# First three tiles loaded together by pairs of channel blocks, channels outside and tiles inside on TensorE, token rows moved later, 17 warm-up matmuls

## The diff under test

Weights come in parts of one or two channel blocks, and the first three tiles come as four transfers of two channel blocks of all three tiles (`first_t`, 384 KB each), laid in the first three raw buffers as [pair, tile, 256]. ScalarE and VectorE split such a part with one instruction each (128x768). TensorE runs channel blocks in order, with the three tiles inside. The loads of token rows and their squares go to later jobs (`ROW_AT`), the first from the start to the job of tile 4. ScalarE runs a small copy at the start, ahead of its first wait for data. There are 17 warm-up matmuls for 13. What isn't shown below are the added semaphores, the arguments and the transposed `w_kif`.

```diff
-WARM_UP = 13
+WARM_UP = 17
 FIRST_TILES = 3
-HALF_KB = KB // 2
-
-FIRST_PARTS = [("w", 0), ("a", 0), ("w", 1), ("w", 2), ("a", 1), ("w", 3), ("a", 2), ("b", 0), ("w", 4), ("w", 5), ("w", 6), ("w", 7),
-               ("b", 1), ("b", 2)]
+
+XQ = 4
+FIRST_PARTS = [("w", 0, 1), ("x", 0), ("w", 1, 2), ("w", 2, 4), ("x", 1), ("w", 4, 6), ("x", 2), ("w", 6, 8), ("x", 3)]
+ROW_AT = [2, 3, 4, 5, 6, 7, 8, 9, 9, 10, 11, 12, 12, 13]
...
+        XF = RAW[:, 0:FIRST_TILES, :].rearrange("p t n -> p (t n)").rearrange("p (q t n) -> p q t n", q=XQ, t=FIRST_TILES)
...
-                for part, i in FIRST_PARTS:
+                for part, i, *end in FIRST_PARTS:
                     if part == "w":
-                        sp.dma_start(WKR[:, i, :], w_kif[i]).then_inc(wk_in[i], 16)
-                    elif part == "a":
-                        sp.dma_start(RAW[:, i, 0:HALF_KB * P], tiles_t[i, :, 0:HALF_KB * P]).then_inc(half_in[i], 16)
+                        sp.dma_start(WKR[:, i:end[0], :], w_kif[:, i:end[0], :]).then_inc(wk_in[i], 16)
                     else:
-                        sp.dma_start(RAW[:, i, HALF_KB * P:], tiles_t[i, :, HALF_KB * P:]).then_inc(raw_in[i], 16)
+                        sp.dma_start(XF[:, i, :, :], first_t[:, i, :, :]).then_inc(first_in[i], 16)
                 load(FIRST_TILES)
                 sp.dma_start(QK[:, :, :], x_own).then_inc(xo_in, 16)
-                load_rows(0)
-                load_rows(1)
                 for j in range(4, NJ):
                     if j == V0:
                         sp.wait_ge(used, C0)
@@ -304,8 +301,9 @@
                         sp.wait_ge(qw_set, NOWN)
                         sp.dma_start(QK[:, :, :], x_own).then_inc(xr_in, 16)
                     load(j)
-                    if 2 <= j - 2 < NPRE:
-                        load_rows(j - 2)
+                    for i in range(NPRE):
+                        if ROW_AT[i] == j - 2:
+                            load_rows(i)
...
-                    act.wait_ge(raw_in[j % NR], 16 * (j // NR + 1))
+                    act.wait_ge(raw_in[j % NR], 16 * (j // NR + (j % NR == FIRST_TILES)))
...
+                act.wait_ge(warm_set, 1)
+                nc.scalar.activation(JUNK[:, 0:1], ones[:, 0:1], ACT.Copy)
                 act.wait_ge(const_in, 16)
-                for part, i in FIRST_PARTS:
+                for part, i, *end in FIRST_PARTS:
                     if part == "w":
-                        wk_high(i)
-                    elif part == "a":
-                        act.wait_ge(half_in[i], 16)
-                        nc.scalar.activation(WH[:, i, 0:HALF_KB], operand(i)[:, 0:HALF_KB], ACT.Copy).then_inc(half_hi, 1)
+                        for k in range(i, end[0]):
+                            wk_high(k, i)
                     else:
-                        act.wait_ge(raw_in[i], 16)
-                        nc.scalar.activation(WH[:, i, HALF_KB:], operand(i)[:, HALF_KB:], ACT.Copy).then_inc(hi_set, 1)
+                        act.wait_ge(first_in[i], 16)
+                        ks = slice(2 * i, 2 * i + 2)
+                        high = nc.scalar.activation(WH[:, 0:FIRST_TILES, ks], XF[:, i, :, :].rearrange("p t (k n) -> p t k n", k=2), ACT.Copy)
+                        high.then_inc(first_hi, 1)
                 nc.scalar.activation(GWH[:, :, :], WKR[:, :, NH * DQK:], ACT.Copy).then_inc(gw_hi, 1)
                 for j in range(NJ):
                     hi(j + AHEAD)
                     if 0 <= j + 2 - C0 < NPRE:
                         key_high(j + 2 - C0)
-                    if j < NPRE:
-                        square_rows(j)
+                    for i in range(NPRE):
+                        if ROW_AT[i] == j:
+                            square_rows(i)
...
-                        wk_low(i)
-                    elif part == "a":
-                        dve.wait_ge(half_hi, i + 1)
-                        nc.vector.tensor_tensor(WL[:, i, 0:HALF_KB], operand(i)[:, 0:HALF_KB], WH[:, i, 0:HALF_KB].bitcast(F32),
-                                                ALU.subtract).then_inc(half_lo, 1)
+                        for k in range(i, end[0]):
+                            wk_low(k)
                     else:
-                        dve.wait_ge(hi_set, i + 1)
-                        nc.vector.tensor_tensor(WL[:, i, HALF_KB:], operand(i)[:, HALF_KB:], WH[:, i, HALF_KB:].bitcast(F32),
-                                                ALU.subtract).then_inc(lo_set, 1)
+                        dve.wait_ge(first_hi, i + 1)
+                        ks = slice(2 * i, 2 * i + 2)
+                        low = nc.vector.tensor_tensor(WL[:, 0:FIRST_TILES, ks], XF[:, i, :, :].rearrange("p t (k n) -> p t k n", k=2),
+                                                      WH[:, 0:FIRST_TILES, ks].bitcast(F32), ALU.subtract)
+                        low.then_inc(first_lo, 1)
+                dve.wait_ge(first_lo, XQ)
+                dve.sem_inc(lo_set, FIRST_TILES)
...
-                    for j, ks in ((0, (0, 1, 2)), (1, (0, 1, 2)), (0, (3,)), (1, (3,)), (2, (0, 1, 2, 3)),
-                                  (0, (4, 5, 6, 7)), (1, (4, 5, 6, 7)), (2, (4, 5, 6, 7))):
-                        pe.wait_ge(half_lo if ks[0] < HALF_KB else lo_set, j + 1)
-                        for k in ks:
-                            pe.wait_ge(wk_lo, k + 1)
+                    for k in range(KB):
+                        pe.wait_ge(first_lo, k // 2 + 1)
+                        pe.wait_ge(wk_lo, k + 1)
+                        for j in range(FIRST_TILES):
                             last = keys(j, k)
                             if k == KB - 1:
                                 last.then_inc(used, 1)
...
-            blocks=blocks, w_kif=w_kif, tiles_r=tiles,
-            tiles_t=np.ascontiguousarray(tiles.reshape(NPRE, P, KB, P).transpose(0, 3, 2, 1)).reshape(NPRE, P, D),
+            blocks=blocks, w_kif=w_kif, tiles_r=tiles, tiles_t=turned,
+            first_t=np.ascontiguousarray(turned[0:FIRST_TILES].reshape(FIRST_TILES, P, XQ, 2 * P).transpose(1, 2, 0, 3)),
```

More of the change, by code:

```diff
@@ L94 @@
 AHEAD = NHL - 1
-assert V0 % 2 == 0
+assert V0 % 2 == 0 and len(ROW_AT) == NPRE
 SMALL = dict(norm=KB, head_norm=KB, final=KB, conv=CW * KB, b_if=2 * NH, m=NH, n=NH, conv_state=2 * KB,
@@ L134, in link, with build @@
         self.eng.wait_ge(self.sem, self.n)
-def build(nc, blocks, w_kif, tiles_t, tiles_r, x_own, small_in, state_c, y_out, ys_out, c_out, m_out, conv_out, cs_out, ns_out, ms_out):
+def build(nc, blocks, w_kif, first_t, tiles_t, tiles_r, x_own, small_in, state_c, y_out, ys_out, c_out, m_out, conv_out, cs_out, ns_out, ms_out):
     top, first = ExitStack(), ExitStack()
@@ L239, in build @@
         gw_hi, gw_lo, og_mm, gt_set = sem("gate_w_hi"), sem("gate_w_lo"), sem("own_gates_mm"), sem("own_gates_rows")
-        half_in = [sem(f"half_in{j}") for j in range(FIRST_TILES)]
-        half_hi, half_lo = sem("half_hi"), sem("half_lo")
+        first_in = [sem(f"first_in{j}") for j in range(XQ)]
+        first_hi, first_lo = sem("first_hi"), sem("first_lo")
         z_done, warm_set, rx_log, y_scaled, yr_set, y_last, ymean_set, y_turned, yact_set, ytail_set = (
@@ L389, in hi, with wk_high @@
                     nc.scalar.activation(WH[:, j % NHL], operand(j), ACT.Copy, scale=scale).then_inc(hi_set, 1)
-                def wk_high(k):
-                    act.wait_ge(wk_in[k], 16)
+                def wk_high(k, part):
+                    act.wait_ge(wk_in[part], 16)
                     nc.scalar.activation(WKH[:, k, :], WKR[:, k, :], ACT.Copy, scale=small("norm", k)).then_inc(wk_hi, 1)
@@ L568, in lo @@
                         return
-                    dve.wait_ge(hi_set, j + 1)
+                    dve.wait_ge(hi_set, j + 1 - FIRST_TILES)
                     high = WH[:, j % NHL].bitcast(F32)
@@ L862, in _ @@
                 dve.wait_ge(const_in, 16)
-                for part, i in FIRST_PARTS:
+                for part, i, *end in FIRST_PARTS:
                     if part == "w":
-                        wk_low(i)
-                    elif part == "a":
-                        dve.wait_ge(half_hi, i + 1)
-                        nc.vector.tensor_tensor(WL[:, i, 0:HALF_KB], operand(i)[:, 0:HALF_KB], WH[:, i, 0:HALF_KB].bitcast(F32),
-                                                ALU.subtract).then_inc(half_lo, 1)
-                    else:
-                        dve.wait_ge(hi_set, i + 1)
-                        nc.vector.tensor_tensor(WL[:, i, HALF_KB:], operand(i)[:, HALF_KB:], WH[:, i, HALF_KB:].bitcast(F32),
-                                                ALU.subtract).then_inc(lo_set, 1)
+                        for k in range(i, end[0]):
+                            wk_low(k)
+                    else:
+                        dve.wait_ge(first_hi, i + 1)
[5 more added lines that the diff above has]
+                dve.sem_inc(lo_set, FIRST_TILES)
                 dve.wait_ge(gw_hi, 1)
@@ L1183, in out @@
```

(10 more changed lines are left out.)

## The program it belongs to

```python
def layer(x, C0, n0, m0, conv0, ...):        # x: 2048 prompt tokens x 1024, and 8 sample tokens
    xn = rmsnorm(x, norm_w)
    proj = xn @ w_in                         # 1024 x 10248
    q, k, v, i_pre, f_pre, o_pre, z_m, b_g, c_g, x_c, z_c, g_m, g_c = split(proj)
    h, C1, n1, m1 = mlstm_chunkwise(q, k, v, i_pre + b_i, log_sigmoid(f_pre + b_f), C0, n0, m0)
    y_m = (headnorm(h) * sigmoid(o_pre) * silu(z_m)) @ w_proj_m
    y_c = (silu(z_c) * b_g * short_conv(c_g * x_c, conv0, conv_w)) @ w_proj_c
    out = x + (sigmoid(g_m) * y_m + sigmoid(g_c) * y_c) @ w_out
    return out, C1, n1, m1, conv1            # all float32
```

## The kernel as it stood

| | |
|---|---|
| time, median of 3 | 523.6 us |
| time of the profiled execution | 523.64 us |
| its span, slowest core (3) | 521.9 us |
| spans of the 8 cores | 520.4 to 521.9 us |
| PE (TensorE matmuls) busy | 509.6 us, 98% |
| DVE (VectorE) busy | 296.4 us, 57% |
| ACT (ScalarE) busy | 233.9 us, 45% |
| PE share of the chain that ended last | 96% |
| mean granted TensorE clock, cores | 0.989 to 0.992 |

### Its profile

One profiled execution on the slowest core, in us unless ns is written; L12 is line 12 of the kernel. 1 busy time (PEld: TensorE's weight loads), 2 busy tenths in 40 slices (PEclk: granted clock), 3 DMA queues, 4 the chain that ended last, 5 costly groups with the idle time before them and its releaser, 6 DMA issues.

```text
span 521.9 us, 10597 instructions; the slowest of 8 cores (520.4 to 521.9 us)
## 1 busy us (share of the span) xinstructions
PE 509.6 (98%) x3853; PEld 490.3 (94%) x3853; DVE 296.4 (57%) x495; ACT 233.9 (45%) x377; POOL 47.3 (9%) x45
## 2 busy tenths in 40 slices
PE   6999999999999999999999999999999999999994
PEld 6999999999998888889999999999999999999994
DVE  2625643355899454361347666876678455657642
ACT  4556563344452322353443546435554445434541
POOL 2240000100045212000000000000000000000031
PEclk8999999999999999999999999999999999999998
DMA  8977666354354333223255444555455455575452
GB/s 206 318 250 237 212 199 206 111 165 137 123 195 133 110 122 119 83 82 114 90 154 191 141 162 148 177 163 161 140 184 155 149 182 185 179 244 175 151 123 81
DMA packets 24390, 84.23 MB, mean 161 GB/s; under 512 B 3092, under 2 KB 3220, under 8 KB 24084
## 3 DMA queue, kind: packets, MB, share of 16 engines
q1 hardware_dynamic: 24196, 83.03, 50.0%
q10 hardware_dynamic: 144, 0.52, 0.3%
HBM read 81.42 MB, written 2.12 MB: 160 GB/s over the span
## 4 chain that ended last, share of the span: by engine, by line
PE 96%; DMA 1%; DVE 0%; ACT 0%; issue 0%; SPq 0%; POOL 0%; DVEq 0%; ACTq 0%; POOLq 0%
PE bank L958 57%; PE bank L922 16%; PE bank L946 15%; PE bank L970 2%; DMA k_prefix<-w_kif 1%; PE bank L1060 1%; PE bank L1059 1%; PE bank L1058 1%; PE bank L995 1%; PE bank L1031 0%; PE bank L1040 0%; PE bank L1064 0%; PE bank L1106 0%; PE bank L1071 0%; PE bank L1077 0%
## 5 line engine op out<-in xcount | busy, mean ns | idle before, releaser
L575 DVE TENSOR_TENSOR operand_lo<-operand_raw,operand_hi 128x1024 fp32r<-128x1024 f32 x115 | 140.8, 1224 | 118.9 <-ACT operand_hi L389 115.0
L958 PE MATMUL bank<-xn_hi,operand_hi 128*128 128x258 f32 (+1 forms) x640 | 183.7, 287 | 0.0
L958 PE MATMUL bank<-xn_hi,operand_lo 128*128 128x258 f32 (+1 forms) x640 | 180.9, 283 | 0.0
L958 PE MATMUL bank<-xn_lo,operand_hi 128*128 128x258 f32 (+1 forms) x640 | 180.1, 281 | 0.0
L389 ACT ACTIVATE operand_hi<-operand_raw 128x1024 fp32r<-128x1024 f32 x115 | 121.1, 1054 | 48.1 <-PE bank L958 25.5
L958 PEld LDWEIGHTS bank<-xn_hi,operand_hi 128*128 128x128 f32 x640 | 120.5, 188 | 0.8 <-issue 0.2
L958 PEld LDWEIGHTS bank<-xn_lo,operand_hi 128*128 128x128 f32 x640 | 120.6, 188 | 0.3
L958 PEld LDWEIGHTS bank<-xn_hi,operand_lo 128*128 128x128 f32 x640 | 120.1, 188 | 0.0
L922 PE MATMUL bank<-wk_hi,operand_hi 128*128 128x260 f32 x224 | 65.0, 290 | 2.9 <-DVE operand_lo L868 2.7
L922 PE MATMUL bank<-wk_hi,operand_lo 128*128 128x260 f32 x224 | 64.4, 288 | 0.0
L922 PE MATMUL bank<-wk_lo,operand_hi 128*128 128x260 f32 x224 | 64.4, 287 | 0.0
(11 more groups left out here) (254 smaller groups left out, 580.7 us busy)
## 6 DMA issues: line engine op xcount, KB each, us to landing
operand_raw<-blocks SPq DMA_DIRECT2D x104, 512.0 KB, 3.6
token_rows<-tiles_r SPq DMA_DIRECT2D x14, 512.0 KB, 4.9
operand_raw<-tiles_r SPq DMA_DIRECT2D x14, 512.0 KB, 3.8
operand_raw<-tiles_t SPq DMA_DIRECT2D x11, 512.0 KB, 6.0
k_prefix<-w_kif SPq DMA_DIRECT2D x8, 260.0 KB, 8.2
q_and_k<-x_own SPq DMA_DIRECT2D x2, 1040.0 KB, 10.0
operand_raw<-tiles_t SPq DMA_DIRECT2D x6, 256.0 KB, 8.4
c_out<-C_state SPq DMA_DIRECT2D x1, 514.0 KB
```

The costliest lines, as they stand in the source:

```text
L575: ins = nc.vector.tensor_tensor(WL[:, j % NHL], operand(j), high, ALU.subtract)
L958: last = nc.tensor.matmul(row_of(b, n), w[:, s, k, :], x[:, k, c0:c0 + n], start=(k == 0 and m == 0), stop=(k == KB - 1 and m == 2))
```

## Timing with the edit

New time over old: 1.0123, so slower.

The changed kernel takes 530.2 us (median of 4 runs, 529.1 to 530.99) against 523.5 us before: 1.0123 times as long, 95% interval 1.011 to 1.0136. It is slower by 6.7 us.

What follows compares the result with a forecast made beforehand. TensorE was taken as the bound, so only losses at the start could come back: 1.0 (later start) - 3.4 (clock) - 0.2 (wait) = -2.6 us, near 521.0 us. Predicted 521.2 us, range 520.4 to 524.2.

Steps and rivals of the forecast that it cites:

- Token rows moved later stay off TensorE's path and count zero: Loads and squares of token rows in later jobs: claimed to lie off TensorE's path, sized at zero.
- the clock at the start: Start of TensorE's work: some 6.8 us at 1.2 GHz lose half, 3.4 us, all regained if the clock stays full.
- a wait of 0.2 us: TensorE's wait for the low weights, the other loss at the start: 0.2 us, counted as regained.
- the later start: Larger first operand part, 384 KB for 256, and longer split: real work starts 1.0 us later, near 10.1 us.
- supply: Early operand parts: 36 matmuls take about 4 us, the next pair's 904 KB about 3 us, so TensorE no longer stalls.
- the kept clock: After the start gap: clock stays full, for -2.6 us; held a little likelier than both cases of a drop together.
- The chain from ScalarE's first part to the first matmul: At the start: 768 columns to split instead of 512 lengthen its 1.68 us by at most half, estimated 0.5 us.
- The first real matmul: TensorE's start of real work: forecast near 10.1 us instead of 9.14 us.
- The warm-up: TensorE's start: four more matmuls add 0.9 us and move its end to 7.3 us.
- the gap behind it: TensorE idle between warm-up and real work: stays near 2.8 us but is entered later, with steady work following.
- The strongest way to no gain: At the start: the gap drops the clock just the same, the later start eats the gain, 523.9 us; no separate chance.

## Looking back

### Why the prediction was wrong

The forecast was 521.2 us, faster; the kernel takes 530.2 us, slower by 1.23% (1.1% to 1.36%), far outside the range of 520.4 to 524.2.

**Main cause of the outcome: the token rows moved later, through the order of SyncE's issues.** Token rows are the second loading of the first 14 tiles, for their sums of squares. Each such load waits for a free row buffer, that is for ScalarE's square of the row tile two before it, and the weight loads stand behind it in program order. In the new list of jobs for the rows, jobs 9 and 12 have two each. (A job is one operand that TensorE multiplies.) The operand loads of jobs 12, 13, 15 and 16 are thereby released one job ahead of their use instead of two. On the slowest core the weights of job 16 went out 0.8 us before ScalarE wanted them, instead of 14.6 us. ScalarE stood idle for them for 5.99 us, and VectorE, which makes the rest of each split operand, was late in turn. TensorE waited 5.6 us for VectorE, which copies the core's own gates only behind the rests of jobs 16 and 17. Then TensorE's clock was at 1.2 GHz until about 110 us. Against the slowest core of before, this core came to the turning of its gates 5.2 us later (104.3 against 99.1 us) and needed 2.3 us more from there to its end. With the late rows alone put into the kernel before, it takes 530.68 us; the whole change with the rows put back takes 522.66 us; the whole change with the rows late and a third row buffer takes 522.57 us, without the wait.

The Trainium skill, "DMA: Bandwidth & Descriptors", section "Anatomy of one DMA — SWDGE (gpsimd) path", says that a wait on a semaphore takes place on the issuing sequencer, before the transfer is dispatched, and not in the DMA engines. The trace agrees: from 88 to 92 us, while SyncE waited for the square of row tile 11, the transfers were busy for 0.11 of the time, and from 91.77 us on it issued one row load and four weight loads within 3.6 us.

**The step that failed: "Token rows moved later stay off TensorE's path and count zero".** It looked at what the rows are used for, which is late, and not at what else waits behind them. The term that was put at zero is +7.1 us in the kernel before (523.57 to 530.68) and +7.5 us with the rest of the change in place (522.66 to 530.2). The warning could have been read beforehand: the list has doubled entries, there are two row buffers, and the job of the square in front of each weight load is a matter of counting.

**The term that was mis-sized: the clock at the start.** The forecast took back all of the 3.4 us lost at half clock and a wait of 0.2 us, less 1.0 us for the later start, for -2.6 us. With the token rows put back and the rest of the change kept, it was -0.9 us (522.66 against 523.57). Three things were off.

First, the clock gives back less than 3.4 us; TensorE stood idle for part of the time for which it was low. From its first real matmul to the first one of job 14 the slowest core of before needed 87.0 us (9.14 to 96.12 us, mean clock 0.77 from 5 to 20 us). With the whole change but the late rows, two cores that kept the clock needed 84.1 and 85.1 us (9.82 to 93.90 and 9.47 to 94.60): 1.9 to 2.9 us less, in which the 0.2 us of the other wait are included.

Second, supply was forecast to stall TensorE no longer. On six of the eight cores, still with the rows put back, it waited again for the next operand part or weights near 12 to 15 us, 0.3 to 0.9 us in all (0.9 on the core that needed 85.1 us). The forecast's working for this has 36 matmuls take 4 us "at 11 to 12 starts per us", which would be 3.0 to 3.3 us. The x11 of a stretch of 1 us counts every matmul that touches it; they start 0.12 us apart (168 in 20 us), and 36 take 4.3 us.

Third, the time is that of the slowest of eight cores, and each core keeps or loses the clock for itself. The forecast gave the kept clock one chance for all of them together. Of the ten runs with the rows put back, the five in which every core had a mean clock of 0.994 or more have a median of 522.17 us, and the five in which one or two cores were below it 522.75 us. So this is worth 0.6 us; even with the clock kept everywhere the gain was 1.4 us and not 2.6.

The Trainium skill, "TensorE: Matmul & The Clock Gate", Part 1 ("The HAM clock gate"), under "What's actually happening", says that the activity window is free-running, so that where a kernel's matmuls fall in it varies. The trace agrees: in the changed kernel core 0 kept its clock over a gap of 2.98 us between warm-up and work, and core 2 lost it after one of 1.95 us.

**What held.** The clock at the start is what there was to win: with 13 warm-up matmuls, the rows as before and the rest of the new start the kernel takes 523.54 us, no faster than before, and with 17 it takes 522.66. The chain from ScalarE's first part to the first matmul was forecast to grow to 2.2 us and measured 2.16. The first real matmul, forecast near 10.1 us, came at 9.37 to 10.43 us over the cores of the changed kernel. The warm-up, forecast to end at 7.3 us, ended at 6.8 to 8.4 us, and the gap behind it, forecast at 2.8 us, was 1.3 to 3.5 us. The strongest way to no gain, named at 523.9 us, was about the clock too, and was not the way in which the gain was lost.

What stays open: why the same transfer lands sooner on some cores than on others. In the changed kernel core 0 got the weights of job 16 within 5.2 us of their issue and core 4 in 6.8 us, and core 0 was 7 us ahead of core 4 at that issue; it was not traced further than the waits shown. Open too is what four more warm-up matmuls alone would give with the old order of loads.

### What to carry to other kernels

When loads of two streams share one issuing queue, count for each load of the critical stream which event releases everything in front of it, and how many jobs that lies ahead of the use; moving an unhurried stream later, or doubling it in one job, can use up that lead although its bytes matter to nobody. A further buffer for the unhurried stream gives the lead back without moving anything. A gain in the clock at the start of a program on eight cores counts only as far as the unluckiest core gets it, and here that took 0.6 us off a gain of 1.4. Time at the low clock is a loss only where the engine was busy in it.

### What the runs showed of the hardware

One stall of TensorE is paid twice: on core 4 a wait of 5.6 us was followed by the clock at 1.2 GHz until about 110 us, some 2.5 us more. In the two kernels with late rows and two row buffers, seven cores waited there for 3.0 to 6.3 us, and the clock of all seven fell to 1.2 GHz, during the wait or within 2 us after it. Three of them, with waits of 3.0, 3.7 and 3.8 us, came back to 2.4 GHz after about 3.4 us; the other four, with waits of 3.2, 5.6, 5.7 and 6.3 us, after about 6.8 us. The three cores with waits of 0.2, 0.9 and 1.4 us kept 1.00. The span of a core and the time of the program thus grow by more than the view of waits shows.
